# Reordering the projections of a hybrid attention layer: the neighbourhood queries ahead of the seven-product projections, operand sums behind later weight parts, three parts requested ahead of a gate load

## The chip, the cores and the metric

The kernel runs on one core of one Trainium2 chip. The metric is the device time of one execution in microseconds. The engines are named as in the profile: PE (TensorE, with PEld for its weight loads), DVE (VectorE), ACT (ScalarE), POOL (GpSimd), SP (SyncE, which here only requests transfers).

## The reference

One layer over 256 latent tokens and 256 context tokens, width 1024, all in float32. The part that matters here:

```python
h_lat = modulate(rmsnorm(x, g_mix), mod[0], mod[1])      # mod = silu(c) @ w_ada + b_ada, 6 x 1024
h_ctx = modulate(rmsnorm(ctx, g_mix), mod_c[0], mod_c[1])
zl, zc = split_in(h_lat @ w_in), split_in(h_ctx @ w_in)   # 14 pieces: nq nk nv | hq ff fb hi hg | gq gkv | gates
a_lat = neighbourhood_attention(na_q, na_k, na_v, na_kc, na_vc, rpb)   # bias table added to the scores
o_lat = hgrn2_scans(...)                                  # gated scan, both directions, context state first
c_lat = grouped attention over context and latent keys
x = x + mod[2] * (sum_i sigmoid(gate_i) * (branch_i @ w_branch_i)) @ w_out
x = x + mod[5] * moe(modulate(rmsnorm(x, g_ffn), mod[3], mod[4]))      # 16 experts, top 2 inside the best group
```

## The kernel before

Every engine has a program of its own, written out by hand in order, and engines wait for each other on counters. What an engine does next never depends on what is ready.

**PE.** The input projections come as fills: one PSUM bank of 128x512 results each. `ff`, `fb` (forget gates), `hq`, `hg` come first. Then the scan is built in eight levels (`level(0)` to `level(7)`): a level is 16 records of 128x128 products on PE, two masked copies out of PSUM on DVE (`products`, L1640), then a join of three multiplies on DVE (`join`, L1652, L1653, L1656), of which the first two must be done before ACT's copy `level_keys` (L756), and that before the next level on PE. So between two levels PE is given other work of about 7 us.

That work is, in the kernel before, the projections `hi`, `nk` and `nv`, each done with seven half-size products in place of eight (a Strassen-like scheme: `first`, `fourth`, `second`, `sixth`, `seventh`, `fifth`, `third`, all L944). It needs sums of weight quarters, which POOL makes (`weight_sums`: L606, L608, L609; `last_weight_sum`: L616), and seven additions of products, which DVE makes (`add_product`, L1680). `fourth("nk")` waits until DVE has done all seven additions of `hi`. The projection `nq` (neighbourhood queries, two fills at L908) stood behind level 7, around `ctx_state`.

**POOL.** It computes the rest of the modulation vector: 32 parts of the matrix `w_ada`, 512 KB each, in two buffers. A part is a multiply by the conditioning (L644, one tensor_tensor of 128x1024, or, for the parts 11 to 19, two tensor_scalar at L642), an add of its two halves (L649) and an add to the running sum (L650); the first part of each four has only L647. The weight sums are put in at fixed parts (`if q == 9` and so on).

**SP.** One queue, in program order. For each name of `FRONT` it waits until the slot of its weights is free, requests the weights (L510), and then the parts of `PARTS_BEHIND` (L522); the request of part q waits until POOL has done part q-2, which frees its buffer. Behind the load of `gkv` stands `na_bias` (L518), the table of the neighbourhood scores; it lies where the operand sums lay and so waits for the product `fifth("nv")`.

**Attention.** 16 steps. In step i PE computes two score banks (L1113), turns a part of the modulation (L1103), applies the values of the step before (L1136), runs one fill (L912, L918, L908) and turns the probabilities (L1121). DVE adds the bias (L1781, first use of `na_bias`), takes maxima, normalises (L1791, two ops), reduces a modulation part (L1551), in steps 0 and 1 takes a reciprocal of the scan's norms (L1742), in step 2 scales by it (L1753, L1754), and only then copies the turned probabilities (L1619) that PE needs for L1103 and L1136 of the next step.

```python
for n, name in enumerate(FRONT):                         # SP
    ...
    sp.dma_start(slot[s][:, 0:cols], d["front_w"][n, :, 0:cols]).then_inc(w_in_[s], 16)
    if name == "gkv":
        sp.wait_ge(part_ready, product_no("nv", 6))
        sp.dma_start(na_bias, d["na_bias"]).then_inc(bias_in, 16)
    for q in PARTS_BEHIND.get(name, ()):
        if q > 1:
            sp.wait_ge(ada_part_used, q - 1)
        sp.dma_start(ada_part[q % 2], d["ada_w"][q, :, :]).then_inc(ada_in[q % 2], 16)
```

Of the kernel before, what the change touches and what calls it, by code (L numbers as in the profile page):

```python
# [39 lines left out]
ROUTES = GCOLS + NE  # L40


FRONT = ["ff", "fb", "hq", "hg", "hi", "nk", "nq", "nv", "gq", "gkv"]
FRONT += [f"gate{i}" for i in range(6)]
FRONT += ["br0", "br1", "br2", "out0", "out1"]
FSLOTS = 3
# [34 lines left out]
def sums_no(name, last):  # L81

    return 7 * SEVEN.index(name) + last
# [20 lines left out]
FILLS += [(f"out{i}", t, "dve") for t in range(NT) for i in range(2)]  # L104
PBANKS = 3
WARM = (7, 4, 1, 3)
BANK_OF = [{("ff", 3): 7, ("nq", 0): 0, ("nq", 1): 2}.get(f[:2], n % PBANKS) for n, f in enumerate(FILLS)]
ROW_GROUPS = (4, 5, 10, 11)
POOLED = (6, 7, 8, 9, 4, 5, 10, 11)
LOOP_SUMS = 6  # L110
PARTS = 4
PART_K = KD // PARTS
PARTS_BEHIND = {name: range(4 * i, 4 * i + 4) for i, name in enumerate(("hq", "hg", "hi", "nk", "nq", "nv"))}
PARTS_BEHIND["gq"], PARTS_BEHIND["gate0"] = range(24, 26), range(26, 32)


def fill_no(name, i=0):
    return [f[:2] for f in FILLS].index((name, i))
# [27 lines left out]
LEVELS = 8  # L146
# [22 lines left out]
def build(nc, d):  # L169

    ctx = ExitStack()
    with ctx:
# [218 lines left out]
        def wait_emptied(eng, n):  # L391

            who, count_ = emptied(n)
            eng.wait_ge(out_by[who], count_)
# [177 lines left out]
        def _(pool):  # L572
# [45 lines left out]

            pool.wait_ge(c_ready, 1)
            for q in range(PARTS * len(POOLED)):  # L620
                if q == 9:
                    weight_sums("hi")
                if q == 12:
                    last_weight_sum("hi")
                if q == 14:
                    weight_sums("nk")
                if q == 16:
                    last_weight_sum("nk")
                if q == 20:
                    weight_sums("nv")  # L630
                if q == 24:
                    last_weight_sum("nv")
                g, k0 = POOLED[q // PARTS], q % PARTS * PART_K
                pool.wait_ge(ada_in[q % 2], 16 * (q // 2 + 1))
                if q == LOOP_SUMS * PARTS:
                    pool.wait_ge(xy_ready, LEVELS + 2)
                if q == 4 * PARTS:
                    pool.wait_ge(shared_out, shared_no("kc", 3) + 1)
                w = ada_part[q % 2].rearrange("p (k c) -> p k c", k=PART_K)
                if 11 <= q < 20:  # L640
                    for k in range(PART_K):
                        last = pool.tensor_scalar(w[:, k, :], w[:, k, :], cvec[:, k0 + k, 0:1], None, ALU.mult)  # L642
                else:
                    last = pool.tensor_tensor(w, w, cvec[:, k0:k0 + PART_K, 0:1].broadcast_to([P, PART_K, 512]), ALU.mult)  # L644
                link(last)
                if k0 == 0:
                    ins = pool.tensor_tensor(ada_sum[g], w[:, 0, :], w[:, 1, :], ALU.add)  # L647
                else:
                    link(pool.tensor_tensor(w[:, 0, :], w[:, 0, :], w[:, 1, :], ALU.add))  # L649
                    ins = pool.tensor_tensor(ada_sum[g], ada_sum[g], w[:, 0, :], ALU.add)  # L650
                ins.then_inc(ada_part_used, 1)
                pool.wait_ge(ada_part_used, q + 1)
                if q % PARTS == PARTS - 1:
                    pool.sem_inc(ada_summed, 1)
# [48 lines left out]
        def _(act):  # L703
# [59 lines left out]
                act.activation(out_part(name, 0, 0), product_bank(name, 1)[:, :].rearrange("p (a b) -> p a b", a=2),  # L763
                               ACT.Copy).then_inc(part_copied, 1)

            for n in range(fill_no("hi")):
                fill(n)
            level_keys(1)
            for v in range(LEVELS):
                if 0 < v < LEVELS - 1:  # L770
                    level_keys(v + 1)
                if v == 1:
                    copy_first("hi")
                if v == 4:
                    copy_first("nk")
            fill(fill_no("nq", 0))
            fill(fill_no("nq", 1))
            copy_first("nv")

            act.wait_ge(shared_out, shared_no("o", 1) + 1)  # L780
# [98 lines left out]
        def _(pe):  # L879
# [7 lines left out]
            def fill(n, ks=range(KD)):  # L887
# [3 lines left out]
                before = [m for m in range(n) if BANK_OF[m] == BANK_OF[n]]  # L891
                if before and ks[0] == 0:
                    wait_emptied(pe, before[-1])
                if name == "nq":
                    pe.wait_ge(out_by["sums"], sums_no("nk", 4))
                if name == "gq":
                    wait_emptied(pe, fill_no("nv"))
                g = FRONT.index(name)
# [48 lines left out]
            def first(name):  # L947

                take_slot(FRONT.index(name))
                if name == "hi":  # L950
                    wait_emptied(pe, fill_no("hg", 1))
                    pe.wait_ge(mix_out, MIXES)
                if name == "nk":
                    pe.wait_ge(out_by["sums"], sums_no("hi", 4))
                if name == "nv":
                    wait_emptied(pe, fill_no("nk"))
                part_product(name, 1, w_part(name, 0, 0), x_part(0, 0))

            def fourth(name):

                pe.wait_ge(sums_ready, 1)
                if name == "nk":
                    wait_emptied(pe, fill_no("hi"))
                if name == "nv":
                    wait_emptied(pe, fill_no("nq", 1))
                part_product(name, 4, w_part(name, 1, 1), x_sums[2])

            def second(name):
# [229 lines left out]
            fill(fill_no("hg", 1))  # L1198
            ctx_keys((2, 3))
            level(0)  # L1200
            first("hi")
            fourth("hi")
            level(1)
            second("hi")
            sixth("hi")
            level(2)
            seventh("hi")
            fifth("hi")
            level(3)
            third("hi")  # L1210
            first("nk")
            level(4)
            fourth("nk")
            second("nk")
            level(5)
            sixth("nk")
            seventh("nk")
            level(6)
            fifth("nk")
            third("nk")  # L1220
            level(7)
            fill(fill_no("nq", 0))
            ctx_state()
            fill(fill_no("nq", 1))
            across()
            first("nv")
            fourth("nv")
# [290 lines left out]
        def _(dve):  # L1518
# [179 lines left out]
            def sum_of_third(name):  # L1698

                add_product(name, 7, 3, 7, (0, 1), (0, 1))  # L1700
# [3 lines left out]
            for v in range(1, LEVELS):  # L1704
                products(v)
                dve.wait_ge(v_step, steps[0])
                dve.wait_ge(xy_ready, v + 1)
                join(v)
                if v == 2:
                    sums_of_first("hi")  # L1710
                    sums_of_seventh("hi")
                if v == 3:
                    sums_of_fifth("hi")
                    sum_of_third("hi")
                if v == 5:
                    sums_of_first("nk")
                if v == 6:
                    sums_of_seventh("nk")
                    sums_of_fifth("nk")
                if v == LEVELS - 1:  # L1720
                    sum_of_third("nk")

            for q in range(2):
                shared_copy(shared_no("s0", q), S0[:, 4 * q:4 * q + 4, :].rearrange("p a b -> p (a b)"))
            for dr in range(2):
                shared_copy(shared_no("lev8", dr), AT[:, NT + dr, :])
            dve.wait_ge(v_step, steps[0])
# [557 lines left out]
```

## Time and profile before

| | |
|---|---|
| median of 3 runs | 697.48 us (696.63 to 697.70) |
| the profiled execution | 697.12 us, its span 695.1 us |
| PE busy | 679.4 us, 98% of the span |
| DVE, ACT, POOL busy | 325.3, 106.7, 239.1 us |
| granted TensorE clock | 0.997 of full speed |

The span is what the trace covers; 2.0 us of the profiled execution lie outside it. Positions in the trace are microseconds from the span's start.

### The profile page before, as it was taken

The numbers are of one execution on the slowest core, as the hardware profiler recorded it, in microseconds if no ns is written. First come the engines' busy times: TensorE is split into PE (matmuls) and PEld (weight loads), VectorE is DVE, ScalarE is ACT, GpSimd is POOL, SyncE is SP. The second block draws the span as 40 slices with busy tenths as digits, with TensorE's granted clock in tenths as the row PEclk, the third lists the DMA queues.
The fourth block names the chain that finished last, engine by engine and source line by source line (L and its number), as shares of the span: only waits on it lengthen the run. The fifth ranks groups of instructions, "written<-read, shape, count | busy, mean of one in ns | idle before, by whom it ended". The sixth has DMA issues, their size and how long they took to land.

```text
span 695.1 us, 8395 instructions
## 1 busy us (share of the span) xinstructions
PE 679.4 (98%) x3432; PEld 445.6 (64%) x3432; DVE 325.3 (47%) x531; ACT 106.7 (15%) x188; POOL 239.1 (34%) x155
## 2 busy tenths in 40 slices
PE   9999999999999999999999999999999999999995
PEld 5444587979989567777877888667435534434431
DVE  3459697796632687754343233336303203202214
ACT  4011011111001222321221140013000000000013
POOL 0029999999999594800000000000000000000014
PEclk9999999999999999999999999999999999999998
DMA  8993551341417744433491149866999999999993
GB/s 353 416 407 101 211 227 74 140 180 61 185 59 270 305 128 172 186 122 121 180 410 60 78 134 424 350 256 237 397 417 423 418 422 421 420 421 421 421 414 132
DMA packets 29512, 183.74 MB, mean 264 GB/s; under 512 B 3543, under 2 KB 5975, under 8 KB 14624
## 3 DMA queue, kind: packets, MB, share of 16 engines
q1 hardware_dynamic: 27456, 178.72, 64.7%
q0 software_dynamic: 1584, 3.97, 1.5%
q8 instruction: 29, 0.48, 0.3%
q10 hardware_dynamic: 432, 0.49, 0.2%
q14 instruction: 11, 0.09, 0.0%
HBM read 178.15 MB, written 6.82 MB: 266 GB/s over the span
## 4 chain that ended last, share of the span: by engine, by line
PE 75%; POOL 15%; DMA 4%; DVE 3%; issue 2%; ACT 1%; SPq 0%; POOLq 0%; DVEq 0%
PE bank L1431 21%; PE bank L908 14%; PE bank L944 6%; PE bank L925 6%; PE bank L1389 4%; POOL sb L644 3%; PE bank L931 3%; PE bank L1190 3%; PE bank L1113 2%; POOL sb L650 2%; PE bank L1136 2%; POOL sb L649 2%; PE bank L912 2%; PE bank L1121 2%; POOL sb L642 2%
## 5 line engine op out<-in xcount | busy, mean ns | idle before, releaser
L1431 PE MATMUL bank<-sb 128*64 128x512 f32 x768 | 166.8, 594 | 0.7 <-ACT sb L837 0.7
L685 POOL DMA_INDIRECT y_rows<-sb,token_rows x7 | 7.0, 1002 | 359.9 <-DVE sb L2049 335.1
L908 PE MATMUL bank<-sb 128*128 128x256 f32 x576 | 128.1, 381 | 0.0
L1431 PEld LDWEIGHTS bank<-sb 128*64 128x64 f32 x768 | 54.3, 137 | 106.5 <-issue 103.7
L908 PEld LDWEIGHTS bank<-sb 128*128 128x128 f32 x576 | 108.4, 190 | 16.2 <-issue 2.4
L944 PE MATMUL bank<-sb 128*128 128x256 f32 x336 | 74.1, 380 | 1.6 <-POOL sb L609 1.6
L944 PEld LDWEIGHTS bank<-sb 128*128 128x128 f32 x336 | 63.3, 190 | 9.9 <-POOL sb L609 1.8
L1619 DVE COPY sb<-bank 128x512 f32<-128x512 f32 x45 | 29.2, 684 | 82.5 <-PE bank L1121 54.4
L2009 DVE TENSOR_TENSOR sb<-sb,bank 128x512 f32<-128x512 f32 x8 | 5.5, 688 | 99.0 <-PE bank L1431 99.0
L644 POOL TENSOR_TENSOR sb<-sb 128x1024 f32<-128x1024 f32 x23 | 47.8, 2076 | 9.5 <-DMA sb<-ada_w 7.7
L925 PE MATMUL bank<-sb 128*128 128x256 f32 x192 | 41.9, 380 | 0.0
L925 PEld LDWEIGHTS bank<-sb 128*128 128x128 f32 x192 | 36.4, 190 | 5.0 <-issue 0.2
L650 POOL TENSOR_TENSOR sb<-sb 128x512 f32<-128x512 f32 x24 | 34.8, 1449 | 1.9
L642 POOL TENSOR_SCALAR sb<-sb 128x512 f32<-128x512 f32 x18 | 34.8, 1944 | 0.6
L649 POOL TENSOR_TENSOR sb<-sb 128x512 f32<-128x512 f32 x24 | 32.0, 1332 | 1.9
L2000 DVE TENSOR_SCALAR sb<-bank,sb 128x128 f32<-128x128 f32 x64 | 21.8, 404 | 17.8 <-PE bank L1389 17.6
L1190 PE MATMUL bank<-sb 128*128 128x512 f32 x64 | 29.0, 599 | 0.7 <-DVE sb L1571 0.7
L1389 PE MATMUL bank<-sb 128*128 128x128 f32 x224 | 27.9, 278 | 0.0
L904 PE MATMUL bank<-sb 128*128 128x512 f32 x64 | 27.6, 592 | 0.0
L792 ACT ACTIVATE sb<-bank,sb 128x512 f32<-128x512 f32 x32 | 21.8, 685 | 37.1 <-DVE sb L1784 37.1
L1389 PEld LDWEIGHTS bank<-sb 128*128 128x128 f32 x224 | 26.1, 192 | 0.0
L2049 DVE SCALAR_TENSOR_TENSOR sb<-bank,sb 128x512 f32<-128x512 f32 x14 | 10.5, 751 | 26.9 <-PE bank L1431 26.9
(260 smaller groups left out, 810.8 us busy)
## 6 DMA issues: line engine op xcount, KB each, us to landing
sb<-expert_w SPq DMA_DIRECT2D x90, 1024.0 KB, 17.6
sb<-front_w SPq DMA_DIRECT2D x19, 2048.0 KB, 8.4
sb<-ada_w SPq DMA_DIRECT2D x32, 512.0 KB, 3.7
sb<-ada_mix SPq DMA_DIRECT2D x4, 2048.0 KB, 19.8
sb<-expert_w SPq DMA_DIRECT2D x12, 512.0 KB, 10.9
sb<-xcT SPq DMA_DIRECT2D x4, 512.0 KB, 6.4
sb<-front_w SPq DMA_DIRECT2D x4, 512.0 KB, 20.5
y_rows<-sb SPq DMA_DIRECT2D x4, 512.0 KB, 24.0
```

Source lines behind the costliest of these rows:

```text
L642: last = pool.tensor_scalar(w[:, k, :], w[:, k, :], cvec[:, k0 + k, 0:1], None, ALU.mult)
L644: last = pool.tensor_tensor(w, w, cvec[:, k0:k0 + PART_K, 0:1].broadcast_to([P, PART_K, 512]), ALU.mult)
L649: link(pool.tensor_tensor(w[:, 0, :], w[:, 0, :], w[:, 1, :], ALU.add))
L650: ins = pool.tensor_tensor(ada_sum[g], ada_sum[g], w[:, 0, :], ALU.add)
L904: ins = pe.matmul(ps[:, :], lhs(w, k, i * P), hT[:, k, :], start=(k == 0), stop=(k == KD - 1))
L908: ins = pe.matmul(ps[:, c * L:(c + 1) * L], lhs(w, k, (2 * i + c) * P), hT[:, k, 0:L], start=(k == 0), stop=(k == KD - 1))
L925: ins = pe.matmul(ps[:, c * L:(c + 1) * L], lhs(w, k, (2 * i + c) * P, D), src[:, k, :], start=(k == 0), stop=(k == 3))
L944: ins = pe.matmul(o, left, right, start=(k == 0), stop=(k == 3))
L1190: ins = pe.matmul(banks[BANK_OF[i]][:, :], lhs(slot[0], k, i * P), hT[:, k, :], start=(k == 0), stop=(k == KD - 1))
L1389: ins = pe.matmul(banks[i][:, c * P:(c + 1) * P], x_nat[:, t, (4 * i + c) * P:(4 * i + c + 1) * P], S[:, t, :], start=(t == 0), stop=(t == ...
L1431: ins = pe.matmul(bank[e * CAP:(e + 1) * CAP, :], lhsT[:, k, e * CAP:(e + 1) * CAP], weights_at(k, e), start=(k == 0), stop=(k == parts - 1))
L1619: dve.tensor_copy(dst, shared_wait(n)[:, :]).then_inc(shared_out, 1)
```

## The change

The projections are put in another order: `nq` comes ahead of `hi`, as two fills behind level 0 and level 1, and `hi`, `nk` move one to two levels later. With it the counters that PE waits on, the places of ACT's copies and DVE's additions move. POOL's weight sums stand at later parts, the tensor_scalar form is used for the parts 9 to 16 in place of 11 to 19. SP asks for part 26 ahead of the load of `gkv`, and for the parts 27 and 28 ahead of the load of `gate0`.

```diff
-FRONT = ["ff", "fb", "hq", "hg", "hi", "nk", "nq", "nv", "gq", "gkv"]
+FRONT = ["ff", "fb", "hq", "hg", "nq", "hi", "nk", "nv", "gq", "gkv"]
...
-BANK_OF = [{("ff", 3): 7, ("nq", 0): 0, ("nq", 1): 2}.get(f[:2], n % PBANKS) for n, f in enumerate(FILLS)]
+BANK_OF = [7 if f[:2] == ("ff", 3) else n % PBANKS for n, f in enumerate(FILLS)]
...
-PARTS_BEHIND = {name: range(4 * i, 4 * i + 4) for i, name in enumerate(("hq", "hg", "hi", "nk", "nq", "nv"))}
-PARTS_BEHIND["gq"], PARTS_BEHIND["gate0"] = range(24, 26), range(26, 32)
+PARTS_BEHIND = {name: range(4 * i, 4 * i + 4) for i, name in enumerate(("hq", "hg", "nq", "hi", "nk", "nv"))}
+PARTS_BEHIND["gq"], PARTS_BEHIND["gkv"], PARTS_BEHIND["gate0"] = range(24, 27), range(27, 29), range(29, 32)
...
             for q in range(PARTS * len(POOLED)):
-                if q == 9:
+                if q == 12:
                     weight_sums("hi")
-                if q == 12:
+                if q == 15:
                     last_weight_sum("hi")
-                if q == 14:
+                if q == 16:
                     weight_sums("nk")
-                if q == 16:
+                if q == 18:
                     last_weight_sum("nk")
-                if q == 20:
+                if q == 21:
                     weight_sums("nv")
-                if q == 24:
+                if q == 22:
                     last_weight_sum("nv")
...
-                if 11 <= q < 20:
+                if 9 <= q < 17:
...
@@ PE
             level(0)
+            fill(fill_no("nq", 0))
+            level(1)
+            fill(fill_no("nq", 1))
+            level(2)
             first("hi")
             fourth("hi")
-            level(1)
+            level(3)
             second("hi")
             sixth("hi")
-            level(2)
+            level(4)
...
-            level(7)
-            fill(fill_no("nq", 0))
-            ctx_state()
-            fill(fill_no("nq", 1))
             across()
...
@@ DVE
-                if v == 2:
+                if v == 4:
                     sums_of_first("hi")
                     sums_of_seventh("hi")
-                if v == 3:
+                if v == 5:
                     sums_of_fifth("hi")
                     sum_of_third("hi")
-                if v == 5:
-                    sums_of_first("nk")
-                if v == 6:
-                    sums_of_seventh("nk")
-                    sums_of_fifth("nk")
-                if v == LEVELS - 1:
-                    sum_of_third("nk")
+            sums_of_first("nk")
+            sums_of_seventh("nk")
...
+            sums_of_fifth("nk")
+            sum_of_third("nk")
```

Line numbers of the changed kernel are 2 lower from L1000 to L1700 and 5 lower behind it.

On SP's queue, from the load of `gq` (the first L510) to that of `gate2`; L510 with 128x2048 is `gkv`, the next one `gate0`, and `ada_part_used` is POOL's counter of finished parts:

```order
 L510 DMA sb<-front_w 128x4096 [waits fill_ready]
-L522 DMA sb<-ada_w 128x1024 [waits ada_part_used] x2
+L522 DMA sb<-ada_w 128x1024 [waits ada_part_used] x3
 L510 DMA sb<-front_w 128x2048 [waits fill_ready]
 L518 DMA sb<-na_bias 128x3072 [waits part_products_ready]
+L522 DMA sb<-ada_w 128x1024 [waits ada_part_used] x2
 L510 DMA sb<-front_w 128x4096 [waits fill_ready]
-L522 DMA sb<-ada_w 128x1024 [waits ada_part_used] x6
+L522 DMA sb<-ada_w 128x1024 [waits ada_part_used] x3
 L510 DMA sb<-front_w 128x4096 [waits fill_ready] x2
```

One more part stands ahead of `gkv` and `na_bias`, two stand between `na_bias` and `gate0`, and three are left behind `gate0`.

On POOL, from part 8 on, in the kernel before:

```order
L644 TENSOR_TENSOR sb<-sb 128x1024 [waits ada_part_used,ada_in0]
L647 TENSOR_TENSOR sb<-sb 128x512 [waits pool_step]
L606 TENSOR_TENSOR sb<-sb 128x1024 [waits weights_in1,ada_part_used]
L608 TENSOR_TENSOR sb<-sb 128x1024 [waits operand_sums_ready]
L609 TENSOR_TENSOR sb<-sb 128x4x256
L644 TENSOR_TENSOR sb<-sb 128x1024 [waits ada_in1]
```

and in the changed kernel:

```order
L644 TENSOR_TENSOR sb<-sb 128x1024 [waits ada_part_used,ada_in0]
L647 TENSOR_TENSOR sb<-sb 128x512 [waits pool_step]
L642 TENSOR_SCALAR sb<-sb 128x512 [waits ada_in1,ada_part_used]
L642 TENSOR_SCALAR sb<-sb 128x512
L649 TENSOR_TENSOR sb<-sb 128x512 [waits pool_step]
L650 TENSOR_TENSOR sb<-sb 128x512 [waits pool_step]
L642 TENSOR_SCALAR sb<-sb 128x512 [waits ada_in0,ada_part_used]
```

Behind part 8 there now stand three parts in the tensor_scalar form, and only then the three weight sums of `hi`.

On DVE, around level 5, in the changed kernel (L1638 copies a level, L1650, L1651, L1654 are its join, L1678 an addition of products):

```order
L1678 TENSOR_TENSOR sb<-bank,sb 128x2x256 [waits fill_out_sums,part_products_ready] x3
L1638 COPY_PREDICATED sb<-masks,bank 128x512 [waits shared_out,shared_ready] x2
L1650 TENSOR_TENSOR sb<-sb 128x64x16 [waits xy_ready,vector_step]
L1651 TENSOR_TENSOR sb<-sb 128x64x16
L1654 TENSOR_TENSOR sb<-sb 128x64
L1678 TENSOR_TENSOR sb<-bank,sb 128x2x256 [waits fill_out_sums,part_products_ready] x2
L1678 TENSOR_TENSOR sb<-bank,sb 128x2x256 [waits fill_out_sums,fill_ready]
```

The last three additions of `hi`, which stood behind the join of level 3, now stand behind that of level 5; all additions of `nk` stand behind the last level.

## Rows read from the trace of the kernel before

**Rows 1.** The page, busy time of each engine.

```profile
PE 679.4 (98%) x3432; PEld 445.6 (64%) x3432; DVE 325.3 (47%) x531; ACT 106.7 (15%) x188; POOL 239.1 (34%) x155
```

**Rows 2.** The waits of PE: line, releaser, us in total, times, longest.

```profile
PE bank L944 <- POOL sb L609: 1.6, 1, 1.6
...
PE bank L1032 <- DVE sb L1619: 1.3, 1, 1.3
PE bank L1103 <- DVE sb L1619: 0.9, 1, 0.9
```

**Rows 3.** Timeline near 101 us: start, duration, what, idle before.

```profile
101.18 3.22 POOL L606 TENSOR_TENSOR sb<-sb 128x1024 f32<-128x1024 f32 x1
102.11 3.37 DVE L1614 TENSOR_TENSOR sb<-sb 128x1024 f32<-128x1024 f32 x1
```

**Rows 4.** Timeline near 154 us, DVE beside POOL's tensor_scalar.

```profile
153.91 4.83 POOL L642 TENSOR_SCALAR sb<-sb 128x512 f32<-128x512 f32 x2
...
155.05 1.21 DVE L1652 TENSOR_TENSOR sb<-sb 128x1024 f32<-128x1024 f32 x1
```

**Rows 5.** Timeline ahead of `fourth("nk")` on PE.

```profile
151.64 2.27 DVE L1680 TENSOR_TENSOR sb<-bank,sb 128x512 f32<-128x512 f32 x3
...
154.05 6.28 PE L944 MATMUL bank<-sb 128*128 128x256 f32 x28 [1.62 <-POOL sb L609]
```

**Rows 6.** Timeline of PE and ACT, from level 3 to the keys of level 4.

```profile
141.48 1.95 PE L1011 MATMUL bank<-sb 128*128 128x128 f32 x16
...
149.26 1.06 ACT L756 ACTIVATE sb<-sb 128x1024 f32<-128x1024 f32 x1 [9.34 <-DVE sb L1653]
```

**Rows 7.** Timeline of POOL, parts 19, 24 (end), 26 and 31 (end).

```profile
189.72 3.10 POOL L642 TENSOR_SCALAR sb<-sb 128x512 f32<-128x512 f32 x2
...
226.53 1.27 POOL L647 TENSOR_TENSOR sb<-sb 128x512 f32<-128x512 f32 x1
...
240.20 1.90 POOL L644 TENSOR_TENSOR sb<-sb 128x1024 f32<-128x1024 f32 x1 [7.74 <-DMA sb<-ada_w]
...
267.61 1.27 POOL L650 TENSOR_TENSOR sb<-sb 128x512 f32<-128x512 f32 x1
```

**Rows 8.** Timeline of SP's queue, from the load of `gkv` on.

```profile
222.41 0.43 SPq L510 DMA_DIRECT2D sb<-front_w  x1
227.44 0.33 SPq L518 DMA_DIRECT2D sb<-na_bias  x1
230.90 0.33 SPq L510 DMA_DIRECT2D sb<-front_w  x1
231.27 26.77 SPq L522 DMA_DIRECT2D sb<-ada_w  x6
```

**Rows 9.** DMA issues: KB each, median us from issue to landing.

```profile
sb<-ada_w SPq DMA_DIRECT2D x32, 512.0 KB, 3.7
...
sb<-na_bias SPq DMA_DIRECT2D x1, 1536.0 KB, 6.4
sb<-front_w SPq DMA_DIRECT2D x1, 1024.0 KB, 5.8
```

**Rows 10.** Timeline of DVE in steps 0, 1 and 2 of the attention.

```profile
233.91 0.43 DVE L1781 TENSOR_TENSOR bank<-bank,sb 128x256 f32<-128x256 f32 x1 [2.31 <-DMA sb<-na_bias]
...
237.18 0.88 DVE L1791 TENSOR_SCALAR sb<-sb 128x512 f32<-128x512 f32 x2
...
241.84 1.22 DVE L1619 COPY sb<-bank 128x512 f32<-128x512 f32 x2
...
246.33 2.14 DVE L1791 TENSOR_SCALAR sb<-sb 128x512 f32<-128x512 f32 x2
...
256.94 3.06 DVE L1791 TENSOR_SCALAR sb<-sb 128x512 f32<-128x512 f32 x2
```

**Rows 11.** Timeline of PE in step 0 and the start of step 1.

```profile
230.70 1.88 PE L1073 MATMUL bank<-sb 128*128 128x512 f32 x4
...
243.55 1.09 PE L1136 MATMUL bank<-sb 128*64 128x128 f32 x16
```

More of the change, by code:

```diff
@@ L764, in copy_first @@
                                ACT.Copy).then_inc(part_copied, 1)
-            for n in range(fill_no("hi")):
+            for n in range(fill_no("nq")):
                 fill(n)
@@ L771, in _ @@
                     level_keys(v + 1)
-                if v == 1:
+                if v < 2:
+                    fill(fill_no("nq", v))
+                if v == 3:
                     copy_first("hi")
-                if v == 4:
+                if v == 6:
                     copy_first("nk")
-            fill(fill_no("nq", 0))
-            fill(fill_no("nq", 1))
             copy_first("nv")
@@ L893, in fill @@
                     wait_emptied(pe, before[-1])
-                if name == "nq":
-                    pe.wait_ge(out_by["sums"], sums_no("nk", 4))
                 if name == "gq":
@@ L950, in first @@
                 if name == "hi":
-                    wait_emptied(pe, fill_no("hg", 1))
+                    wait_emptied(pe, fill_no("nq", 0))
                     pe.wait_ge(mix_out, MIXES)
@@ L961, in fourth @@
                 pe.wait_ge(sums_ready, 1)
+                if name == "hi":
+                    wait_emptied(pe, fill_no("nq", 1))
                 if name == "nk":
                     wait_emptied(pe, fill_no("hi"))
-                if name == "nv":
-                    wait_emptied(pe, fill_no("nq", 1))
                 part_product(name, 4, w_part(name, 1, 1), x_sums[2])
@@ L1200, in _ @@
             level(0)
+            fill(fill_no("nq", 0))
+            level(1)
+            fill(fill_no("nq", 1))
+            level(2)
             first("hi")
             fourth("hi")
-            level(1)
+            level(3)
             second("hi")
             sixth("hi")
-            level(2)
+            level(4)
             seventh("hi")
             fifth("hi")
-            level(3)
+            level(5)
             third("hi")
             first("nk")
-            level(4)
+            level(6)
             fourth("nk")
             second("nk")
-            level(5)
+            level(7)
             sixth("nk")
             seventh("nk")
-            level(6)
+            ctx_state()
             fifth("nk")
             third("nk")
-            level(7)
-            fill(fill_no("nq", 0))
-            ctx_state()
-            fill(fill_no("nq", 1))
             across()
```

## The prediction

> **What bounds the kernel now.** I read the page first: PE is busy for 98% of the span [rows 1], so time can only be won or lost in PE's idle stretches, and those of the whole span are a few waits. Then the waits of PE [rows 2]: 1.6 us at L944, 1.3 us at L1032, 0.9 us at L1103 lie in the part that the change touches. Then the timelines of POOL, DVE and SP around these three, and around step 0 of the attention, because a wait hidden behind 98% may be hidden narrowly. The reader is to see there that one chain has almost no reserve: the table `na_bias` lands, DVE starts step 0 at 233.91 after waiting 2.31 us for it, and ends it with the copies at 241.84 + 1.22 = 243.06; PE's L1136, which needs the second copy, runs at 243.55 [rows 10, 11]. PE doesn't show a wait there, but only 0.5 us lie between.
>
> **The change part by part.**
>
> *PE's work.* The two `nq` fills have the same count of products as the pairs of half products that stood behind levels 0 and 1, and nothing is added. 0 us.
>
> *The wait at L1032.* PE waits 1.26 us there (1.3 in the list [rows 2]) because DVE comes late to the copies: its multiplies at L1614 to L1617 take 3.37 us each while POOL's L606 (3.22 us) and its like run beside them [rows 3]. Beside POOL's tensor_scalar a multiply of the same size takes 1.21 us, and it is POOL that is stretched, from 3.10 to 4.83 us [rows 4, 7]. The change puts tensor_scalar parts there. Three multiplies get about 2.1 us shorter each, 1.3 are needed: -1.3 us, bounds -1.3 and 0.
>
> *The wait at L944.* The list names POOL, but the code makes `fourth("nk")` wait for DVE's seven additions of `hi`; three of them end at 151.64 + 2.27 = 153.91, and PE starts at 154.05 [rows 5]. They were late because the join ahead of them ran beside POOL's weight sums. In the new order these additions again stand behind a join and right before `fourth("nk")` (behind level 5), and POOL comes to the sums of `nk` at about 160, when that join runs. From the end of level 3 at 143.43 to the end of L756 at 150.32 were 6.9 us [rows 6], just what PE's cover of 7 us hides. So beside levels 1 and 5 something between 0 and 2 us of new wait is likely; I take 1.0. Both waits and the new one: -1.3 - 1.6 + 1.0 = -1.9 us, bounds -2.9 and 0, at PE's arrival in step 0 (230.70 before [rows 11]).
>
> *SP's queue.* This is what I think decides. `gkv` was requested at 222.41, and `na_bias` at 227.44, when its product was done [rows 8]. Now part 26 stands ahead of both, and its request waits until POOL has done part 24. That was at 226.53 + 1.27 = 227.80 [rows 7]. In the new order POOL has the same parts and sums up to there, with one part fewer in the tensor_scalar form (3.10 against 1.90 us [rows 7]): 1.2 us earlier, 226.6. How its instructions fall against DVE's moves that either way, since each such meeting costs POOL about 1 us (3.22 for L606) and there are dozens; I take bounds of 224.6 and 228.4. So `gkv` is requested some 4 us later than before, and `na_bias` directly behind it, at about the same time as before but with 1536 KB ahead of it that were mostly gone before.
>
> Transfers of this queue land one behind the other: part 26, requested at 231.27 behind `gate0` (2048 KB), landed at 240.20, while `na_bias` landed at 233.9 [rows 7, 8, 10]: 2560 KB in 6.3 us, 406 KB per us. A part alone takes 3.7 us for 512 KB [rows 9], of which 1.3 by that rate, so 2.4 are fixed. From the request of part 26: 2.4 + (512 + 1024 + 1536)/406 = 2.4 + 7.6 = 10.0 us (sizes from [rows 9]). `na_bias` lands at 226.6 + 10.0 = 236.6 in place of 233.9: +2.7 us, bounds +0.7 and +4.5. That PE arrives 1.9 us earlier in step 0 is then worth nothing, since DVE waits for the table.
>
> *DVE in step 0.* From the table to the end of the copies DVE took 243.06 - 233.91 = 9.15 us, with POOL idle: the two L1791 took 0.88. POOL was idle because part 26 came late (7.74 us [rows 7]). Now parts 26 and 27 are there, and POOL works beside step 0 as it did beside steps 1 and 2, where L1791 took 2.14 and 3.06 us [rows 10]: 1.3 or 2.2 more. I take 1.7, bounds 0 and 2.2. The copies end at 236.6 + 9.15 + 1.7 = 247.45, L1136 runs 0.1 later at 247.55 in place of 243.55: +4.0 us. Of a shorter chain the first 0.4 would be free.
>
> The Trainium skill (SBUF — State Buffer, "Who interferes with whom") says that the port pair that DVE and GpSimd share is an exclusive lock, and that the loser blocks for the whole instruction. By that each of the two L1791 could stand behind a whole POOL instruction, 1.90 and 1.27 us, so 3.2 in place of 1.7, and the total would be 702.5. The rows reach 2.2.
>
> *Step 1* had POOL beside it before, too. DVE's chain is as tight there, and POOL may meet it worse (3.06 for 2.14): I take +0.5, bounds 0 and 0.9.
>
> *Step 2.* PE waited 0.9 us at L1103 for copies that DVE's stretched ops had delayed. POOL ended at 268.9 [rows 7]. Now part 26 is there when part 25 is done, near 231 in place of 240.20, so it ends about 9 us earlier, near 260, before DVE normalises in step 2 (256.94 + 4.5). -0.9 us, bounds -0.9 and 0.
>
> *`gate0`* is requested about 5 us later, but its first fill stands in step 4, some 40 us on: 0, hidden by those fills. Behind step 2 PE has no idle of note until the experts, whose loads were never waited for, so what is lost stays lost.
>
> *Sum* against the profiled execution (697.12, span 695.1): +4.0 + 0.5 - 0.9 = +3.6, 700.7. The median lies 0.36 above that execution; by it 701.1. I say 701.0.
>
> **The rivals.**
>
> *The table is in time (faster).* The mechanism is PE's shorter way to step 0. It decides if L1136 can run at or before 243.55: table plus 9.15 plus 1.7 plus 0.1, so a table at 232.6 or earlier, which is part 24 done at 222.6, 5.2 us before its old end. For it speaks that three DVE multiplies no longer hold POOL at 101 to 111, against it that the rows give a sure saving of 1.2 only. If so, the waits go: -1.3 - 1.6 + 1.0 - 0.9 = -2.8, 694.7; at most -3.8, 693.7. 13 in 100.
>
> *Late, but cheaply (no measurable change).* Part 24 ends at its lower bound, 224.6, the table lands at 234.6 (+0.7), POOL meets L1791 once (1.3): +0.7 + 1.3 - 0.4 - 0.9 = +0.7, 698.2. 17 in 100.
>
> *Late, and POOL stacked worse.* Part 24 at 228.4, L1791 with 2.2 in step 0 and 3.06 in step 1, and the wait of step 2 stays: +4.5 + 2.2 - 0.4 + 0.9 = +7.2, 704.7. It needs all bounds at once; a part of it, around 703, is less rare. 12 in 100.
>
> *As forecast,* 699.5 to 702.5: 58 in 100.
>
> **How the numbers follow.** About 0.2% (1.4 us) is what a measurement can tell from no change: below 696.1 is faster, above 698.9 slower. Faster: 0.13. Slower: the forecast and the stacked case, 0.70. Between: 0.17. The time is that of the likeliest case, 701.0; its own range is 699.5 to 702.5. The range for all reaches down over the cheap case to 696.5, leaving the faster case out, and up to 704.5.
>
> **What would show it.** In the profile after: the request of `gkv` and that of `na_bias` stand directly behind part 26's, at 224 to 229, where `gkv` stood at 222.41. DVE's first L1776 (the old L1781) waits for DMA of `na_bias` for more than 4 us (2.31 before) and starts at 235 to 238. PE shows new waits for DVE's copies (L1617) in step 0 and perhaps step 1, 3 to 6 us together. L1030 (old L1032) has no wait of over 0.4 us, L1101 in step 2 none. POOL has no wait of 7.7 us for `ada_w`. PE starts step 0 at about 229. The prediction is wrong if POOL ends part 24 before 223, if `na_bias` lands in less than 8 us from part 26's request, or if PE's L1134 doesn't follow DVE's copies.

## The result and the profile after

The changed kernel takes 702.65 us (median of 7, 700.8 to 703.78), the kernel before in the same comparison 697.7 (median of 7, 696.63 to 700.59). The ratio is 1.0066 with a 95% interval of 1.0052 to 1.0079: the change makes the kernel slower by 3.6 to 5.5 us. The profiled execution took 702.14 us, its span is 700.2, against 697.12 and 695.1 before.

The page of the changed kernel, busy times and TensorE's granted clock in 40 slices:

```profile
PE 683.5 (98%) x3432; PEld 447.6 (64%) x3432; DVE 318.8 (46%) x531; ACT 106.8 (15%) x188; POOL 238.4 (34%) x154
...
PEclk9999999999999889999999999999999999999998
```

PE has the same 3432 matmuls and the same share of 98%, but 4.1 us more of busy time [rows 1]. Busy time that grows with an unchanged count is a longer duration of some of them. The two digits 8 in the row of the clock say where to look: slices 14 and 15, 228 to 263 us.

The waits of PE in the changed kernel, 60 to 340 us (line, releaser, us in total, times, longest):

```profile
PE bank L1119 <- DVE sb L1786: 2.6, 1, 2.6
PE bank L1119 <- DVE sb L1549: 1.0, 1, 1.0
PE bank L942 <- DVE sb L1678: 1.0, 1, 1.0
PE bank L1101 <- DVE sb L1617: 0.7, 1, 0.7
...
```

The waits at L944 and L1032 and that of step 2 [rows 2] are gone; one of 1.0 is left at L942, and there are three new ones, 4.3 us together (two lines of 0.4 us each are left out; the kernel before has such waits too). The timeline of PE in step 0 shows their places:

```profile
228.61 1.88 PE L1071 MATMUL bank<-sb 128*128 128x512 f32 x4
...
241.64 1.11 PE L1119 MATMUL bank<-sb 128*128 128x128 f32 x4 [2.63 <-DVE sb L1786]
243.74 1.09 PE L1119 MATMUL bank<-sb 128*128 128x128 f32 x4 [0.98 <-DVE sb L1549]
244.75 2.08 PE L1111 MATMUL bank<-sb 64*128 64x512 f32 x4
247.54 1.09 PE L1101 MATMUL bank<-sb 128*128 128x128 f32 x4 [0.70 <-DVE sb L1617]
248.55 1.98 PE L1134 MATMUL bank<-sb 128*64 128x128 f32 x16
```

PE arrives at 228.61, 2.1 us earlier than before (230.70), and runs L1134 at 248.55, 5.0 us later than before (243.55) [rows 11]. From the one to the other it takes 19.94 us in place of 12.85. This distance is what I compare below, since the same code reaches step 0 up to 1.1 us earlier or later from one execution to another. Here is SP's queue:

```profile
228.55 0.43 SPq L510 DMA_DIRECT2D sb<-front_w  x1
229.03 0.43 SPq L518 DMA_DIRECT2D sb<-na_bias  x1
```

then POOL's last instruction of part 24:

```profile
226.89 1.27 POOL L647 TENSOR_TENSOR sb<-sb 128x512 f32<-128x512 f32 x1
```

and DVE in step 0:

```profile
237.83 0.43 DVE L1776 TENSOR_TENSOR bank<-bank,sb 128x256 f32<-128x256 f32 x1 [8.32 <-DMA sb<-na_bias]
...
241.10 1.89 DVE L1786 TENSOR_SCALAR sb<-sb 128x512 f32<-128x512 f32 x2
...
246.77 1.21 DVE L1617 COPY sb<-bank 128x512 f32<-128x512 f32 x2
```

Part 24 ends at 226.89 + 1.27 = 228.16. Only then part 26 can be asked for, and `gkv` and `na_bias` behind it. The table is there at 237.83, 3.9 us later than before [rows 10], and DVE has waited 8.3 us for it. Busy time and granted clock in windows around this (PE, weight load, DVE, ACT, POOL, then the clock, the DMA share and GB/s):

```profile
240.00:244.00 4.00, 1.38 (x6) 1.01 (x7) 3.12 (x6) 1.27 (x3) 3.84 (x3) 0.68 1.06 446
244.00:248.00 4.00, 3.29 (x11) 1.42 (x10) 4.00 (x4) 0.00 (x0) 3.27 (x3) 0.50 0.66 220
248.00:252.00 4.00, 4.00 (x21) 2.61 (x21) 3.05 (x6) 1.56 (x4) 3.16 (x2) 0.54 0.40 136
252.00:256.00 4.00, 4.00 (x11) 1.82 (x10) 4.00 (x4) 0.00 (x0) 3.78 (x3) 1.00 0.39 125
```

From about 242 to 252 the granted clock is 0.50, which is TensorE's lower level of 1.2 GHz. It fell at 241.5, during the wait of 2.63 us. In it the 16 matmuls of L1134 took 1.98 us in place of 1.09.

### The profile page after: what moved, and what is told of

The parts are those of the page before. It is cut to its first block, busy times and chain, and to the rows that moved or that the text cites. A ratio compares the mean times of both kernels' runs of the same rounds, so it can differ in the third digit from the quotient of the medians.

```text
span 700.2 us, 8390 instructions
## 1 busy us (share of the span) xinstructions
PE 683.5 (98%) x3432; PEld 447.6 (64%) x3432; DVE 318.8 (46%) x531; ACT 106.8 (15%) x188; POOL 238.4 (34%) x154
## 4 chain that ended last, share of the span: by engine, by line
PE 88%; DVE 5%; DMA 4%; issue 1%; POOL 1%; ACT 1%; SPq 0%; DVEq 0%; POOLq 0%
PE bank L1429 21%; PE bank L906 18%; PE bank L942 8%; PE bank L923 6%; PE bank L1188 4%; PE bank L902 4%; PE bank L1387 4%; PE bank L929 3%; PE bank L1134 2%; PE bank L1111 2%; PE bank L916 2%; PE bank L1119 2%; PE bank L1009 2%; DMA sb<-y_rows 1%; DMA sb<-na_bias 1%; DMA y_rows<-sb,token_rows 1%
## 5 line engine op out<-in xcount | busy, mean ns | idle before, releaser
L942 PE MATMUL bank<-sb 128*128 128x256 f32 x336 | 74.1, 379 | 1.0 <-DVE sb L1678 1.0
L942 PEld LDWEIGHTS bank<-sb 128*128 128x128 f32 x336 | 63.2, 190 | 9.4 <-issue 1.1
L1617 DVE COPY sb<-bank 128x512 f32<-128x512 f32 x45 | 29.2, 684 | 80.6 <-PE bank L1119 57.9
L650 POOL TENSOR_TENSOR sb<-sb 128x512 f32<-128x512 f32 x24 | 34.7, 1446 | 1.9
L649 POOL TENSOR_TENSOR sb<-sb 128x512 f32<-128x512 f32 x24 | 33.8, 1407 | 1.9
```

Of the source, the lines that this page charges most:

```text
L942: ins = pe.matmul(o, left, right, start=(k == 0), stop=(k == 3))
L1617: dve.tensor_copy(dst, shared_wait(n)[:, :]).then_inc(shared_out, 1)
```

## The experiments

Each is compared with the kernel before, run beside it on the same chip: its median was 697.43 beside e1 to e4, 697.41 beside e7, e8, e9 and the first execution of e6, and 697.98 beside the nine runs of e6, beside e10 and e11. "Step 0" below is the distance from the `osq` products (L1071, or L1073 in the old numbering) to L1134 (L1136).

| kernel | median us | ratio, 95% | table used by DVE at | step 0, us |
|---|---|---|---|---|
| before (first profile) | 697.7 | | 233.91 | 12.85 |
| changed | 702.65 | 1.0066 (1.0052 to 1.0079) | 237.83 | 19.94 |
| e3, new requests alone | 701.93 | 1.0059 (1.0042 to 1.0075) | 238.02 | 16.88 |
| e1, old requests | 697.92 | 1.0011 (0.9997 to 1.0024) | 235.91 | 16.08 |
| e2, table first | 697.43 | 0.9993 (0.998 to 1.0005) | 233.02 | 12.93 |
| e4, PE kept busy | 702.82 | 1.0074 (1.0061 to 1.0087) | 237.72 | 20.21 |
| e6, other form of parts 9 to 11 | 696.32 | 0.9973 (0.9964 to 0.9983) | 233.37 | 15.86 |
| e8, reciprocals later | 700.72 | 1.0042 (1.0027 to 1.0057) | 237.82 | 19.38 |
| e9, before + reciprocals later | 696.96 | 0.9988 (0.9978 to 0.9998) | 234.80 | 12.85 |
| e7, e2 + reciprocals later | 694.69 | 0.996 (0.9946 to 0.9974) | 233.40 | 12.85 |
| e11, e7 in the old order | 697.28 | 0.9992 (0.9983 to 1.0002) | 234.56 | 12.84 |
| e10, e7 + the form of e6 | 693.89 | 0.994 (0.9927 to 0.9953) | 231.01 | 12.85 |

**Is it SP's requests?** Two kernels part the change in two. The one is the changed kernel with the requests of before:

```diff
-PARTS_BEHIND["gq"], PARTS_BEHIND["gkv"], PARTS_BEHIND["gate0"] = range(24, 27), range(27, 29), range(29, 32)
+PARTS_BEHIND["gq"], PARTS_BEHIND["gate0"] = range(24, 26), range(26, 32)
```

> The changed kernel with SP's requests of the parts 24 to 31 as they were before: the parts 24 and 25 ahead of gkv and the table, 26 to 31 behind gate0. Theory A (the table is late because part 26 stands ahead of it): part 25 is requested when POOL has done part 23, at 224.7, the table lands 10 us later at 234.6 in place of 237.8, POOL is idle in step 0, DVE's copies end at 243.8. L1134 runs near 243.9 where it ran at 248.5, and the wait of step 2 stays away: 697 us if the granted clock holds, up to 699.5 if PE's idle time of about 2 us still brings it down. Theory B (the projections in the new order, and how POOL's instructions meet DVE's, cost the time): stays at 701 to 703.

The other is the kernel before with that line of the changed one, and nothing else of it.

> The kernel before with only SP's requests changed as in the change (part 26 ahead of gkv and the table, 27 and 28 ahead of gate0). Theory A: part 24 ends at 227.8, the table lands at 237.6, 3.7 later, POOL works beside step 0, so L1136 runs at 248 to 249 in place of 243.6; the granted clock falls as in the changed kernel: 701 to 704 us. Theory B: same as before, 697.5.

e3 takes 701.93 and e1 697.92. The new requests alone cost what the whole change costs, and the rest of the change alone gives nothing that can be measured. In e3 the table is used at 238.02, as late as in the changed kernel. In e1 part 25 stands ahead of `gkv`; it is asked for when part 23 is done, at 226.36, and the table is used 9.55 us later. (The profiled execution of e1 took 700.64, near the upper end of its 12 runs from 696.6 to 701.14; its table time stands for that execution, not for the median.)

**The table ahead of the other loads.** In the changed kernel SP asks for `na_bias` before `gkv`, and part 26 comes behind `gkv`:

```diff
+                if name == "gkv":
+                    sp.wait_ge(part_ready, product_no("nv", 6))
+                    sp.dma_start(na_bias, d["na_bias"]).then_inc(bias_in, 16)
                 cols = SLOT // 2 if name == "gkv" else SLOT
...
-                if name == "gkv":
-                    sp.wait_ge(part_ready, product_no("nv", 6))
-                    sp.dma_start(na_bias, d["na_bias"]).then_inc(bias_in, 16)
...
-PARTS_BEHIND["gq"], PARTS_BEHIND["gkv"], PARTS_BEHIND["gate0"] = range(24, 27), range(27, 29), range(29, 32)
+PARTS_BEHIND["gq"], PARTS_BEHIND["gkv"], PARTS_BEHIND["gate0"] = range(24, 26), range(26, 29), range(29, 32)
```

> The changed kernel with the table na_bias requested ahead of the load of gkv and of part 26 (parts 24 and 25, table, gkv, parts 26 to 28, gate0, parts 29 to 31). Theory A: the table is requested when its product is done, at 225.2, with at most part 25 ahead of it, lands near 231.7, DVE's chain of 9.2 us plus up to 2 ends by 242.9, so that PE waits at most 1 us in step 0; the two waits that the new order removed are then a gain: 694 to 696 us, below the kernel before. Theory B: 701 to 703.

697.43: the loss is gone, but the gain that I expected isn't there. The table is no longer late and step 0 takes 12.93 us. PE's timeline of e2, L1101 in steps 1 and 2:

```profile
253.18 0.63 PE L1101 MATMUL bank<-sb 128*128 128x128 f32 x4 [0.77 <-DVE sb L1617]
...
265.48 0.63 PE L1101 MATMUL bank<-sb 128*128 128x128 f32 x4 [1.61 <-DVE sb L1617]
```

and DVE's in step 1:

```profile
245.34 3.28 DVE L1786 TENSOR_SCALAR sb<-sb 128x512 f32<-128x512 f32 x2
248.55 0.68 DVE L1549 TENSOR_REDUCE sb<-bank 128x4 f32<-128x512 f32 x1
249.15 3.34 DVE L1737 RECIPROCAL sb<-sb 128x512 f32<-128x512 f32 x1
252.41 1.21 DVE L1617 COPY sb<-bank 128x512 f32<-128x512 f32 x2
```

DVE goes without a pause from L1786 to the copies, and PE waits for these. What PE wins on its way to step 0 ends at DVE, which is as tight in steps 0 to 2 as PE is: L1786 takes 3.28 us beside POOL (0.88 without), and a reciprocal of 3.34 us stands ahead of the copies.

**Does the lower clock cost the time?** The changed kernel, with eight products of 128x256 into a free bank behind the fill in step 0, so that PE doesn't stop while it waits for the table:

```diff
+                if i == 0:
+                    for _ in range(8):
+                        pe.matmul(banks[0][:, 0:256], hT[:, 0, 0:P], hT[:, 0, 0:256], start=True, stop=True)
```

> The changed kernel with 8 more products of 128x256 on PE behind the fill of step 0, into a bank that nobody reads (3.5 us of work in the 2.6 us in which PE waits for the first normalised probabilities, and the 1.0 us behind it). If the half clock from 241.7 to 251.7 follows from PE's idle time, it stays at full speed or falls for a shorter time, and the run is 2 to 3 us faster than the changed kernel (699.5 to 700.5). If the clock falls for another reason, or costs nothing because DVE's chain hides it: 702 to 703.

702.82. The 699.5 to 700.5 didn't come; the number is that of the second case, where the chain of DVE hides the clock. The products fill the wait of 2.6 us (16 records of 3.62 us), but the wait for the copies grows from 0.7 to 2.1 us, L1134 runs at 248.46, and there the clock falls after all, from 247.4 to 250.8 in place of 241.5 to 251.7. So the chain of DVE alone sets L1134 in these two kernels, and what the lower clock costs inside step 0 is hidden behind it. Behind L1134 little is won, since the dip is shorter but still there: 9.06 us to the next L1119, 9.48 in the changed kernel. What the clock costs there the runs of e6 show.

**The form of parts 9 to 11.** The changed kernel multiplies them by tensor_scalar, two instructions a part. This one puts them back to one tensor_tensor each:

```diff
-                if 9 <= q < 17:
+                if 12 <= q < 17:
```

> The changed kernel with parts 9 to 11 multiplied in the tensor_tensor form again. If it is the tensor_scalar form of these parts that freed DVE's multiplies at L1612 to L1615 (1.21 us each where they took 3.37), three of them take about 3.3 us again, PE's wait of about 1.3 us at L1030 is back, and POOL is through with part 10 earlier. If the new place of the two query fills removed that wait, the multiplies may stretch, but L1030 has no wait of over 0.4 us. In the time this is at most 1 us, since the table decides later.

> The changed kernel with parts 9 to 11 in the tensor_tensor form, timed. One look gave 698.05, PE's waits 2.1 us for the copies in step 0 and 0.6 at L1119, the table landed at 233.07 in place of 237.8. Theory A (the tensor_scalar form of parts 9 to 11 made POOL some 4 us late at part 24, and this made the request of the table late): 697.0 to 698.3, 4.4 to 5.6 us under the changed kernel. Rival B (the one look was a lucky one, and the order of the requests alone costs): 700 or more.

The first execution took 698.05, the nine runs after it 696.32 (695.28 to 696.83). Both expectations missed on the size: the first allowed 1 us at most, the second 697.0 at the least. Of the edits of one place in the changed kernel this is the only one that turns the loss into a gain: with SP's new order of requests left as it is, the kernel is 1.2 to 2.5 us faster than before and about 6.3 us faster than the changed one by the medians. POOL and DVE near 101 us in the changed kernel:

```profile
101.52 6.15 POOL L642 TENSOR_SCALAR sb<-sb 128x512 f32<-128x512 f32 x2
...
102.42 1.21 DVE L1612 TENSOR_TENSOR sb<-sb 128x1024 f32<-128x1024 f32 x1
103.67 1.51 DVE L1614 TENSOR_TENSOR sb<-sb 128x1024 f32<-128x1024 f32 x1
105.10 1.21 DVE L1615 TENSOR_TENSOR sb<-sb 128x1024 f32<-128x1024 f32 x1
```

and in e6, from the profile of the nine runs:

```profile
101.40 2.76 POOL L644 TENSOR_TENSOR sb<-sb 128x1024 f32<-128x1024 f32 x1
...
102.32 2.91 DVE L1612 TENSOR_TENSOR sb<-sb 128x1024 f32<-128x1024 f32 x1
105.27 2.17 DVE L1614 TENSOR_TENSOR sb<-sb 128x1024 f32<-128x1024 f32 x1
107.36 2.29 DVE L1615 TENSOR_TENSOR sb<-sb 128x1024 f32<-128x1024 f32 x1
...
222.44 1.27 POOL L647 TENSOR_TENSOR sb<-sb 128x512 f32<-128x512 f32 x1
```

In the tensor_scalar form DVE goes nearly unhindered and POOL pays (6.15 us where the pair takes 3.10 alone); in the tensor_tensor form both pay, but POOL is through after 2.76. Over the three parts POOL needs 6.15 + 3.10 + 3.10 = 12.35 against 3 x 2.76 = 8.28 us for the multiplications. Part 24 ends at 222.44 + 1.27 = 223.71 in place of 228.16, and the table is used at 233.37 in place of 237.83: 4.45 and 4.46 us. What POOL loses from 101 us on comes out at the table 130 us later. It isn't carried along at one size: by the ends of the parts e6 is 1.8 us ahead after part 9, 3.5 after part 11, 8.2 after part 16 and 4.45 after part 21, because POOL in e6 then waits 1.8 us at L606 for a product of PE. PE has no wait at L1030 in e6 either, although DVE's multiplies are stretched to 7.4 us together. So the wait didn't come back with the tensor_tensor form. The fills of `nq` didn't remove it either, as they stand behind L1030 in PE's order.

The two executions of e6 show the clock's cost as well. Both wait 2.1 us for the copies in step 0. In the first the clock then fell (0.64 in this window, at the lower level from 243.5 to 246.9), in the second it didn't:

```profile
244.00:248.00 4.00, 4.00 (x18) 2.26 (x15) 3.08 (x6) 1.56 (x4) 3.84 (x3) 0.64 0.32 123
```

```profile
244.00:248.00 4.00, 4.00 (x23) 2.15 (x19) 3.09 (x6) 1.55 (x4) 3.81 (x3) 1.00 0.43 135
```

From L1134 to the next L1119 PE took 253.01 - 243.38 = 9.63 us in the first and 251.67 - 243.68 = 7.99 in the second, the same as in the kernel before. So one fall of the clock costs 1.6 us here, about what lies between the 698.05 and the median of the nine runs. In the changed kernel the distance is 258.03 - 248.55 = 9.48, 1.5 us over. Part of e6's gain may be of this kind: of the 21 executions of the kernel before beside it, 9 show a mean granted clock of 0.994 and take 698.27 to 699.22 us, the 12 others show 0.996 or more and take 696.95 to 698.07. Against these 12 (median 697.26) e6 gains 0.9 us, and e10 below, compared with the same 21, gains 3.4. Where the clock fell in the 9 is not shown, as no trace of them was kept.

**DVE's chain with more reserve.** The reciprocals and the scaling of the output of the heads stand one step later in DVE's order:

```diff
-                if i < 3:
-                    (o_reciprocal_0, o_reciprocal_1, o_scaled)[i]()
+                if 1 <= i < 4:
+                    (o_reciprocal_0, o_reciprocal_1, o_scaled)[i - 1]()
```

I ran it on the changed kernel (e8), on the kernel before (e9), and on e2 (e7).

> The changed kernel with only DVE's two reciprocals and the scaling one step later (steps 1, 2, 3). Theory A (the late table costs through the scores: PE's L1119 waits 2.6 and 1.0 us for the normalised rows, which stand ahead of the reciprocal; the copies behind it add only 0.7 in step 0): these waits stay, the one at L1101 in step 0 goes, and steps 1 and 2 lose nothing further: 700.5 to 701.7. Rival B (it costs through the copies behind the reciprocal, as the prediction's sum had it: table, plus 9.15 us with the 3.34 in it): the copies end 3.3 us earlier, PE loses 1 to 1.5 us in place of 5.5, and the time is 698.0 to 699.3.

> The kernel before with only DVE's two reciprocals and the scaling one step later. PE waited 0.9 us for the copies in step 2 and nothing in steps 0 and 1, so theory A says 696.5 to 696.9, 0.6 to 0.9 us under the kernel before, and the gain of the table-first kernel with the same move is more than this. If this alone gives 695.5 or less, DVE held PE back in steps 0 and 1 where no wait shows, and the early table has no part in what the better kernel gains.

> The kernel with the table asked for first, and besides it each of the two reciprocals of 128x512 (3.34 us) and the scaling of the heads' output stands one step later in DVE's order: steps 1, 2 and 3 in place of 0, 1 and 2. Theory A (in the table-first kernel PE came 1.2 us earlier through step 0 and lost it again to DVE's copies, 0.8 us in step 1 and 1.6 us in step 2, because POOL's parts beside those steps stretch DVE's multiplies by the reciprocals, and the copies stand behind a reciprocal): step 0 has none of it now, step 2 has 3.3 us in place of 4.5, and step 3, where DVE waited 4.2 us for PE, takes the scaling. PE's waits for the copies in steps 1 and 2 fall from 2.4 us to under 0.5 and the time is 694.5 to 695.5, under both kernels. Rival B (PE's early arrival is lost in POOL's and PE's own order, not to DVE): waits move elsewhere, 697.0 to 697.8.

e8 takes 700.72, as theory A said. The waits at L1119 stay, 2.8 and 1.0 us: PE must wait for the normalised rows (L1786) before it can transpose them. But L1134 comes only 0.6 us sooner counted from PE's arrival (19.38 for 19.94), although DVE's copies end 2.4 us sooner (at 245.54 for 247.98). PE's rows of e8 show why:

```profile
243.72 1.09 PE L1119 MATMUL bank<-sb 128*128 128x128 f32 x4 [0.98 <-DVE sb L1549]
244.74 2.08 PE L1111 MATMUL bank<-sb 64*128 64x512 f32 x4
246.75 1.11 PE L1101 MATMUL bank<-sb 128*128 128x128 f32 x4
247.79 1.10 PE L1134 MATMUL bank<-sb 128*64 128x128 f32 x16
```

From 243.72 on PE waits for nothing, and needs 4.07 us to L1134 at the lower level of its clock. At full speed the second L1119 took 0.56 us to the next line (e4), and L1113 with L1103 took 1.65 in the kernel before, 2.2 together. So, as an estimate from these rows, 1.9 us of e8's step 0 are the clock. In the changed kernel this loss is there too, but nearly all of it hidden behind DVE's reciprocal; without the reciprocal it shows. The other 1.5 us of e8's gain come from behind L1134: it runs at full speed again (1.10 us), as the clock is back at 1.00 from 248 on, and the distance to the next L1119 is 8.01 us.

e9 takes 696.96, just above its range and 0.1 to 1.5 us under the kernel before, at the edge of what can be told; PE's wait of 0.9 us in step 2 is gone. e7 takes 694.69 as expected: PE has no wait of over 0.4 us from step 0 on. By the ratios e8 lies 1.7 us under the changed kernel, e2 5.1 and e7 7.4: the early table and DVE's reserve add up, and a surplus of both together is within the noise.

**What the new order is worth.** The kernel before with the early table and the later reciprocals, without the rest of the change:

> The kernel before with the table asked for first and the reciprocals one step later, so without the new order of the query projection and of the weight sums. Theory A (the new order is worth the 1.3 us by which PE comes earlier to step 0, once the table and DVE let it through): this kernel has the waits of 1.6 and 1.3 us of before and takes 695.7 to 696.7, 1.2 to 1.8 us over the kernel with the new order (694.69). Rival B (the early table and the later reciprocals make the whole gain): 694.4 to 695.2.

697.28, above what either theory gave, and by the ratios 0.32% (2.2 us) over e7, by the medians as they stand 2.6. The osq products stand at 231.08 in its profile and at 228.86 in e7's, again 2.2 us apart, more than the 1.3 that I had read from e2 alone. One pair of profiles can be off by 1 us here; over the six kernels that run the changed kernel's code up to there (the changed one, e1, e2, e4, e7, e8) the products stand at 228.25 to 229.38, over the four in the old order at 230.70 to 231.76, 2.5 us apart in the mean. e11's waits of 1.6 us at L944 and 1.3 at L1032 are those of before; one of 0.7 us is left in step 2.

**All three together.** e7 with the form of e6.

> Table first, reciprocals one step later, and parts 9 to 11 in the tensor_tensor form, all on the changed kernel. In the kernel with the first two, PE has one wait left in the stretch, 1.0 us at the fourth product of nk for POOL's weight sum; POOL is some 4 us earlier with the tensor_tensor form. Theory A (every us that PE waits less is a us of time once DVE has its reserve): that wait goes and the time is 693.4 to 694.0. Rival B (the wait goes over to DVE's sums, as it was in the changed kernel, or the stretched multiplies bring one back): 694.4 to 695.2.

693.89 (5 runs, 693.3 to 694.44), faster than the kernel before by 3.3 to 5.1 us, and the fastest here. The waits of PE from 60 to 340 us:

```profile
PE bank L1101 <- DVE sb L1617: 0.7, 2, 0.5
PE bank L1119 <- DVE sb L1617: 0.4, 1, 0.4
PE bank L1009 <- DVE sb L1617: 0.4, 1, 0.4
...
```

The wait at L942 is gone, as it is in e6. Against e7 it gained 0.8 us by the medians, and their intervals of the ratio (0.9946 to 0.9974, 0.9927 to 0.9953) overlap.

## Why the prediction was right, and where its terms were off

**The sum.** It said 701.0, +3.6 us, by the mechanism that decides: the request of the table stands behind part 26. e3 and e1 show this mechanism from both sides. The time is 702.65, +4.95 by the medians, 0.15 above the forecast's own range (to 702.5) and inside the range for all cases (to 704.5); the end of part 24 and step 1 were too small. The terms:

| term | forecast | measured |
|---|---|---|
| PE's arrival in step 0 | -1.9 | -2.1 |
| end of part 24 | 226.6 | 228.16 |
| from there to the table | 10.0 | 9.7 |
| table | +2.7 | +3.9 |
| DVE's L1786 in step 0 beside POOL | +1.7 | +1.0 |
| L1134 in step 0 | +4.0 | +5.0 |
| to L1119 in step 1 | +0.5 | +1.5 |
| step 2 | -0.9 | -1.0 |
| sum | +3.6 | +5.5 at L1101 of step 2, +5.1 in the span |

**L1134 in step 0** was 1.0 us later than forecast, and that is a balance of errors in both directions: part 24 +1.6, the queue -0.3, L1786 -0.7, and +0.5 from the end of the copies (247.98) to L1134, for which I had 0.1 (L1101 runs ahead of it at the lower clock). That the sum of these came out as near as it did is in part luck.

**Where PE waits** was wrong. The forecast put PE's new waits at DVE's copies (L1617), 3 to 6 us in all. The sum, 4.3, fits; but only 0.7 of it is for the copies. PE waits 3.6 us ahead of them, at L1119, for the normalised rows. e4 and the changed kernel show that DVE's chain to the copies still sets L1134 there, so the sum stands. e8 shows where it doesn't hold: with the copies 2.4 us earlier, L1134 comes 0.6 earlier.

**Step 2** went as forecast, -1.0, but narrowly: POOL ended at 262.78 and not near 260, 0.65 us ahead of DVE's L1786 (263.43).

**The wait at L1032** went as forecast, but for a reason that was wrong. The step said that tensor_scalar parts beside DVE's multiplies remove it. e6 has no tensor_scalar there and has no wait either. What stood beside the multiplies before were POOL's three weight sums [rows 3]; the change moves them behind part 11, and this suffices.

**The wait at L944.** The new wait of 1.0 us was forecast and is there, 0.98, behind level 5 and for the three additions that follow the join (they end at 169.21, PE starts at 169.35). It is the same mechanism as before.

**The end of part 24** is the term that was mis-sized, by 1.6 us. I took one part fewer in the tensor_scalar form as 1.2 us less, the difference of the undisturbed durations 3.10 and 1.90. But what counts is where the form stands. Moved beside DVE's two-input multiplies the first part takes 6.15 us, 3.05 over its undisturbed time, and POOL, which I had let come out ahead, is 0.4 us later than before. The other meetings up to part 24 went both ways; I haven't counted them one by one. That this form makes POOL wait was in [rows 4], and I used it for DVE's side only. With the other form part 24 ends at 223.71 (e6), below my lower bound of 224.6, and the kernel is faster than before: the case to which I gave 13 in 100 hung on the form of three of POOL's parts.

**How early is in time.** For that case I asked for a table at 232.6. e6 has it at 233.37, L1134 at 243.68, 0.1 us later than before, and is still 1.2 to 2.5 us faster. What its trace shows of this is step 2, where PE waited 0.9 us before and doesn't now: DVE's L1786 took 2.26 and 1.62 us in steps 1 and 2, where it took 2.14 and 3.06 before [rows 10], and L1101 of step 2 stands at 264.35 for 265.18. The rest of the gain is not found in a wait.

**DVE beside POOL.** The Trainium skill (SBUF — State Buffer, "Who interferes with whom") says that the pair of ports is an exclusive lock and the loser blocks for the whole instruction. From it I had an alternative of 3.2 us more for L1786 in step 0. It took 1.0 us more there (1.89 for 0.88). The two instructions of L1786 one by one, and POOL's beside them:

```profile
241.10 0.49 DVE L1786 TENSOR_SCALAR sb<-sb 128x512 f32<-128x512 f32 x1
241.50 1.49 DVE L1786 TENSOR_SCALAR sb<-sb 128x512 f32<-128x512 f32 x1
241.17 1.54 POOL L649 TENSOR_TENSOR sb<-sb 128x512 f32<-128x512 f32 x1
```

The first began 0.07 us ahead of POOL and wasn't held; POOL's add took 1.54 for 1.27. The second took 1.49 for 0.48 and ended 0.28 us behind POOL's end. The trace agrees with the rule, and so do all others: in the 13 traces, from 230 to 320 us, 87 instructions of this line (L1791 in the old numbering) took over 0.52 us, and every one ended 0.27 to 0.29 us behind the end of a POOL instruction. What was wrong is the use of it: only one of the two stood behind a POOL instruction, and not for all of its length. In e11, where both did, the two took 3.47 us. The same section says that the order of issue, not the shape of the operation, decides which of the two blocks; at 101 us the trace doesn't agree: POOL's tensor_scalar began 0.90 us ahead of DVE's multiply (101.52 and 102.42), yet it was POOL's pair that lost 3.05 us, while that multiply took its 1.21. In e6, POOL's tensor_tensor began first as well (101.40 and 102.32), and both were stretched. There the form decided.

**Step 1** cost 1.5 in place of 0.5, and not by a worse meeting with POOL: L1786 took 2.52. It was the clock, of which the prediction said nothing. By PE's durations at either level (L1134 1.98 for 1.09, and the fill behind it 7.74 for 7.13) this is 1.5 us.

## What to carry to other kernels

A transfer's place in a queue is a dependence like any other: ask what each request in front of it waits for, and follow that engine back to where its own delay arises, even if that is 130 us earlier. When an instruction's form is changed, cost it at its new place with its new neighbour, for both engines; the undisturbed duration is the wrong row. And where an edit wins time on the busiest engine and the total doesn't move, as with e2, look for a second engine that is just as tight behind it, and give that one reserve in the same edit.

## What the runs showed of the hardware

- In a wait of 2.6 us TensorE's granted clock fell to 0.50, for 10.2 us (241.5 to 251.7, further waits of 1.0 and 0.7 us among them). After a wait of 2.1 us it fell in one profiled execution of e6, for 3.4 us, and not in another. Such a fall cost 1.5 to 1.6 us beyond the wait itself, in the stretch where PE was the engine that set the end, and nearly nothing where PE waited for DVE anyway; in step 0 of e8, where PE didn't wait, it cost 1.9 us by the estimate above.
- A DVE tensor_scalar of 128x512 (L1786, 0.48 us undisturbed) that finds a POOL instruction under way waits for its end: the second of a pair took 1.48 to 1.50 us beside one of about 1.3 us, and 2.11 to 2.15 beside one of 1.9 to 1.96 (87 held instructions, each ending 0.27 to 0.29 us behind POOL's).
- A tensor_scalar of POOL beside two-input multiplies of DVE: POOL's pair 6.15 us in place of 3.10, DVE's 1.21 to 1.51 in place of 1.21. A tensor_tensor of POOL beside the same: 2.76 in place of 1.90, DVE's 2.17 to 2.91.
- The table took 9.7 us from the end of part 24 in the changed kernel and in e6 (228.16 to 237.83, 223.71 to 233.37), and 9.5 to 9.8 in e3, e4 and e8, so the queue's time for the same transfers in the same order repeats well; the estimate from sizes and one rate was 10.0.
